# Attention stage of a two-layer decoder step: the order of the sync queue's first loads, and the pace of the page gathers

### What is the reference?

```
z_ts  = q_t . k_s / sqrt(64) + b_h
A[t,s] = sigmoid(z_ts) * prod_{s<j<t} (1 - sigmoid(z_tj)),  s < t strictly
out_t  = sum_s A[t,s] v_s
```

### Which lines change?

In SyncE's program the small operands of the new tokens move ahead of `load(0)`, and both gate loads move behind `load(1)`. On GpSimd, the first page gather also waits until the first keys and queries of pair 0 have landed, and the pace of the gathers is 5 pages in block 0 and one page for each block from then on.

```diff
             sync.dma_start(pages[:], pages_dram).then_inc(table_in, 16)
             sync.dma_start(row[:], page_rows_dram).then_inc(table_in, 16)
-            load(0)
-            load_gates(0)
             for dst, src in ((qn, win_dram[Q0 * P:(Q0 + NC) * P, WQ:]), (kn, k_dram[:, SEQ:])):
                 sync.dma_start(dst[:], by_chunk(src)).then_inc(sample_in, 16)
             sync.dma_start(vn[:], vb_dram[SEQ:, 0:SBW]).then_inc(sample_in, 16)
@@
             sync.dma_start(new_bias[:].rearrange("a (c r) -> a c r", c=NC)[:, :, 0:2 * TS],
                            bias_rows_dram.rearrange("(c r) a -> a c r", c=NC)).then_inc(rows_in, 16)
+            load(0)
             load(1)
-            load_gates(1)
+            for i in range(2):
+                load_gates(i)
             sync.dma_start(zn[:], by_chunk(win_dram[Z0 * P:(Z0 + NC) * P, WQ:])).then_inc(gates_in, 16)
@@
             pool.wait_ge(indexed, 1)
+            pool.wait_ge(k_first_in, 16)
+            pool.wait_ge(q_in[0], 16)
             fetched = 0
             for s in range(LAST + 1):
-                todo = min(NPAGE, NP + 2 * s if s < 2 * NP else 3 * NP + s - NP)
+                todo = min(NPAGE, NP + 1 + s)
                 while fetched < todo:
                     fetch(fetched)
                     fetched += 1
```

### What does the profiler show before the change?

How to read it: one execution, slowest core, us unless ns; L and a number is a source line. 1 busy time by engine, 2 the same in 40 slices (tenths; PEclk the granted TensorE clock), 3 DMA queues, 4 the chain that set the end, 5 groups by cost and what they waited for, 6 DMA issues and landing times. The chain is left out here.

```text
span 1288.0 us, 19106 instructions; the slowest of 8 cores (1261.0 to 1288.0 us)
## 1 busy us (share of the span) xinstructions
PE 1072.5 (83%) x7300; PEld 925.1 (72%) x7300; DVE 631.3 (49%) x1299; ACT 532.2 (41%) x1018; POOL 300.8 (23%) x302
## 2 busy tenths in 40 slices
PE   0999799969999999079999999476469995589996
PEld 0999699969898988045555555266368884589996
DVE  3885101223654455247666666325625442456663
ACT  4443101232645445236565656233335543344343
POOL 3441000002211110246666664400136000000000
PEclk9999899988999999589999999789679998798899
DMA  5452212351122110673636341037323421835441
GB/s 146 102 133 89 75 50 99 111 156 49 37 99 81 43 66 6 204 242 116 224 124 216 132 137 34 9 77 142 73 78 81 128 45 34 267 114 166 160 151 35
DMA packets 123125, 139.39 MB, mean 108 GB/s; under 512 B 38538, under 2 KB 98954, under 8 KB 121114
## 3 DMA queue, kind: packets, MB, share of 16 engines
q1 hardware_dynamic: 111082, 93.39, 25.8%
q0 software_dynamic: 9216, 33.56, 7.7%
q10 hardware_dynamic: 2736, 11.23, 2.5%
HBM read 113.05 MB, written 25.09 MB: 107 GB/s over the span
## 5 line engine op out<-in xcount | busy, mean ns | idle before, releaser
L273 PE MATMUL projg_acc<-xh,projg_w_hi 128*128 128x412 f32 (+2 forms) x352 | 124.1, 353 | 11.1 <-POOL projg_w_lo L307 11.1
L274 PE MATMUL projg_acc<-xl,projg_w_hi 128*128 128x412 f32 (+2 forms) x352 | 122.0, 346 | 0.0
L275 PE MATMUL projg_acc<-xh,projg_w_lo 128*128 128x412 f32 (+2 forms) x352 | 121.9, 346 | 0.0
L307 POOL TENSOR_TENSOR projg_w_lo<-projg_w_raw,projg_w_hi 128x1024 fp32r<-128x1024 f32 x12 | 37.9, 3157 | 325.9 <-ACT projg_w_hi L303 325.9
L787 POOL TENSOR_TENSOR attn_acc<-attn_acc,attn_sp 128x528 f32<-128x528 f32 (+1 forms) x60 | 78.5, 1309 | 79.7 <-DVE attn_sp L1122 74.9
L273 PE MATMUL proj_acc<-xh,proj_w_hi 128*128 128x412 f32 (+2 forms) x256 | 86.0, 336 | 11.7 <-DVE proj_w_lo L307 11.7
L814 PE MATMUL attn_z<-attn_sp,consts 128*128 128x264 f32 (+2 forms) x256 | 89.7, 432 | 0.0
L275 PE MATMUL proj_acc<-xh,proj_w_lo 128*128 128x412 f32 (+2 forms) x256 | 85.6, 335 | 0.0
L274 PE MATMUL proj_acc<-xl,proj_w_hi 128*128 128x412 f32 (+2 forms) x256 | 85.6, 334 | 0.0
L754 POOL DMA_INDIRECT attn_kvp<-in_pool,attn_index x64 | 65.3, 1020 | 73.8 <-DVE attn_index L1110 63.2
L273 PE MATMUL finish_acc<-finish_xn_hi,finish_w_hi 128*128 128x272 f32 x256 | 78.1, 305 | 4.9 <-DVE finish_xn_lo L1968 4.9
(11 more groups left out here) (311 smaller groups left out, 2724.9 us busy)
## 6 DMA issues: line engine op xcount, KB each, us to landing
finish_w_raw<-in_w_finish SPq DMA_DIRECT2D x48, 512.0 KB, 3.4
tmp_gdn_kv<-projg_y ACTq DMA_DIRECT2D x8, 1028.0 KB, 5.5
proj_w_raw<-in_w_proj SPq DMA_DIRECT2D x16, 512.0 KB, 4.9
gdn_kv<-tmp_gdn_kv SPq DMA_DIRECT2D x16, 512.0 KB, 4.9
rows_x<-in_x SPq DMA_DIRECT2D x15, 512.0 KB, 4.8
projg_w_raw<-in_w_gdn SPq DMA_DIRECT2D x12, 512.0 KB, 3.8
out_vb<-rows_out SPq DMA_DIRECT2D x16, 260.0 KB, 4.8
out_k<-proj_out SPq DMA_DIRECT2D x4, 1028.0 KB, 4.7
```

What stands on the lines that cost most here:

```text
L273: pe.matmul(out, w_hi(c), x_hi(c), start=(c == 0), stop=False)
L274: pe.matmul(out, w_hi(c), x_lo(c), start=False, stop=False)
L275: mm = pe.matmul(out, w_lo(c), x_hi(c), start=False, stop=(c == KC - 1))
L307: eng.tensor_tensor(self.lo[:, n % self.splits], self.raw[:, n % self.raws], self.hi[:, n % self.splits].bitcast(F32), ALU.subtract).then_ ...
```

### How long did it take before?

| | |
|---|---|
| median of 3 runs | 1287.25 us (1287.18 to 1292.15) |
| time of the profiled execution | 1289.86 us |
| its longest span (core 1) | 1288.0 us |
| shortest span (core 5) | 1261.0 us |
| PE busy on core 1 | 1072.5 us, 83% |
| DVE, ACT, POOL busy | 631.3, 532.2, 300.8 us |

### Faster or slower?

Change in run time: -0.88%.

| | before | after |
|---|---|---|
| median of 5 runs | 1289.8 us | 1277.3 us |
| range of the runs in the ratio | 1287.2 to 1292.2 | 1276.6 to 1279.6 |
| profiled execution, longest span | 1288.0 us (core 1) | 1274.8 us (core 1) |
| the wait of L1057 on core 1 | 13.86 us | none |

The ratio is 0.9912, with a 95% interval of 0.989 to 0.9935: about 11 us, 0.9%. Two further runs of the kernel before moved its median from 1287.25 to 1289.8 us; one of them (1338.8 us) was a slow run, and the ratio leaves such runs out. Run once more beside three other kernels, the change had 0.9911 (0.9877 to 0.9945).

The account below looks back on a forecast made before the run. Core 1 sets the time, with VectorE's 13.9 us wait for `new_bias` idling PE at the attention stage's start; -12.7 operands + 3.0 values + 1.0 clock + 0.3 gathers = -8.4 from 1287.25 gives 1278.8 us, range 1273 to 1286.5.

Parts of the forecast that it names:

- the main term: Attention stage's start: VectorE's 13.9 us wait for `new_bias` becomes 1.2 us, so 12.7 us go (8.6 to 13.9).
- the 3.0 us for the values: At `apply(0)`: TensorE waits 2 to 3.4 us for `v`, slowed by the gathers; 3.0 taken, ends 0 and 8.
- the clock's term: After the wait for values: a second short idle time lowers PE's clock again, costing 1.0 us (0 to 3).
- the sum: Core 1's terms together: -12.7 + 3.0 + 1.0 + 0.3 = -8.4 us.
- a late start: Values' pieces begin only after their issue at 538 and some 2 us more: 430 packets, another 1.4 us lost.
- that phase only moves forward with the work: PE's low clock (0.50) for some us after work resumes was taken to shift earlier with the work.
- Gates, GpSimd's waits, pace: Moved gates 0 us; GpSimd's waits 0 (0 to 0.5); fifth page in block 0 costs 0.3; later gathers hidden.
- rival 4: Slower: page gathers exceed their 16.5 us lead and stop TensorE in each of 15 groups; 1294 us; chance 0.06.
- Rival 2: Values are in on time at `apply(0)`, so only the first 12.7 - 0.3 count: 1274.9 us; chance 0.18.
- the page's rule: Each DMA engine takes 9 to 17 descriptors per queue turn, so values would be in before 552; not used in the forecast.
- Rival 1: Values take most back: an 8 us wait at `apply(0)` and 2 of clock leave 2.4 won, 1284.8 us; chance 0.14.

Follow-up runs that it names:

- the order alone: Only SyncE's new order on the kernel before; gathers keep the old pace and the first waits for the index alone; 0.9932, 8.7 us won.
- both experiments: Full change with each gate load behind its own pair's load: 0.9908; full change without GpSimd's two added waits: 0.9896, both against the kernel before.
- the repeat: The full change, unaltered, run once more beside three other kernels on the same chip; 0.9911 of the kernel before, stage 282.1 us.
- the second run with products: Full change plus unused TensorE unit-matrix products: 10 ahead of block 0, 16 in the idle time behind it, 4 in block 1; 0.9898 of the kernel before.

### Why was the prediction right?

The forecast was 1278.8 us, 8.4 under the median shown; measured were 1277.3 us and a gain of 8 to 14 us. The mechanism of the main term is what the runs show: the order alone takes the wait away, and so, for the most part, does holding back the gathers. That the number came so near is in part luck: the 3.0 us for the values didn't fall due on core 1, and the clock's term, set at 1.0, was 3.3. There the stage gained 12.4 - 3.3 = 9.1 us, where the sum said 8.4.

- **The operands' wait.** Forecast: 13.9 becomes 1.2 on core 1, 12.7 us won. It became 0 there, but L1057 came only 12.4 us earlier, since block 0's work ahead of it started later in the stage. The mean of the cores, 12.7 us, agrees by chance: it is a mean wait of 12.9 us that went altogether. The last issue was over 7.4 us after the stage's start, between the unhindered 5.1 and the 8.9 (538) that I took. The count of packets held: 1821 of them in the stretch where 1849 had been. The rate of 308 per us was too low for SyncE's queue by itself, which had 466 just before the gathers.
- **The values.** Forecast: TensorE waits 2 to 3.4 us, 3.0 in the sum. On core 1 it waited 0, on cores 5, 6 and 7 4.20, 2.73 and 0.47: 0.9 us on the mean. This term failed in size, not in kind. The one-for-one sharing is right (397 to 409 and 590 to 590 after the change, 962 to 968 with the order alone). Wrong was where the values stood when it began: I had 1327 packets left, or some 1760 with a late start. Core 1 had some 500 left, since its gathers' packets began only about 13.5 us after the stage's start and not at 12, and the queue ran at up to 400 per us until then. Core 5 had some 1460 left, since its first gather was issued ahead of its values, and waited 4.20 us. The forecast put all cores on one course where there are two.
- **The Trainium skill's rule** (DMA: Bandwidth & Descriptors, "Queues, rings and completion order") has each DMA engine go round its queues, a whole packet of several descriptors at a time. That they take turns agrees with every trace here. That several small pieces pass for each gathered row doesn't: where both queues have work, the counts are equal to about 3%, whether SyncE's pieces are mostly of 512 bytes (590 to 590 on core 5) or to a good part of 32 (641 to 635). For these loads the measurement decides.
- **The clock.** Forecast: 1.0 us, for a second fall during the wait for values, and "that phase only moves forward with the work". The second half of this failed. On core 1 the low clock lasted until after 553, L1059 to `apply(0)` took 14.5 us instead of 11.25, and the term was 3.3 us. Of the mean 2.5 us given back before `apply(0)`, 0.9 are waits for values and 1.4 are TensorE's own matmuls at the lower clock (5.03 against 6.42 us); the rest is a late L857 on core 3. Why the clock rises later is not shown. The fall I had foreseen came on cores 5 and 6, after their waits: core 5 had 0.90 from 550 to 553, and 0.60 in the next 5 us.
- **Gates, GpSimd's waits, pace.** Gates and waits were costed at nothing, and both experiments agree. The pace was costed as harmless; it in fact keeps some 5 us of stage on each core whose first gather is issued ahead of the values. The prediction counted it only inside the values' term ("7 pages under way") and didn't say what the old pace would have done. No group of pages was late: rival 4 didn't occur.
- **Rivals.** Rival 2 (values in time) is what five of eight cores did, and all eight in the repeat, so it had too small a chance; it did so without the page's rule, on the cores that issued their values ahead of the first gather. It was not worth its full 12.4 us because the clock took its share. Rival 1 is what the order alone comes near to on core 7.

### What carries over to other kernels?

When an engine waits for a tiny load, look first at what runs beside its queue and only then at what stands ahead of it: here holding back the page gathers by some 9 us won 9 us of time with the queue's order untouched, and the order won as much with the gathers untouched. After moving small loads ahead of a large one, pace the other queue's traffic so that the large one isn't starved in its turn, and look on every core at which of the two is issued first: a difference of half a microsecond there went with the difference between no wait and 4 us. Before a single stretch's packet rate goes into a forecast, see what else ran in it. And when a stall is removed at the start of a stage, ask whether TensorE's clock is up for the work that comes forward; count the low clock until a row shows it high, not for the time it took before.

### What did the runs show of the hardware that I had not expected?

- The rate of one queue in packets varies by a factor of 7 to 10 with what runs beside it: 540 per us with next to nothing (3238 in 6 us), 466 just before the gathers, 51 to 80 beside them (409, 590 and 641 in 8 us). Beside them it is one packet for each 4 KB row, whatever the size of its own.
- SyncE stood 20.46 us in the issue of two gate loads of 132 KB each, behind loads of many pieces, and this cost nothing, since only `zn`, first used at the stage's end, was issued behind them.
- The granted clock rose at different times after the same work: on core 0 of the repeat by 544 us, on core 4 only by 551, and 2.2 us of `apply(0)` went with it. Once up, it fell again after a stretch with 0.40 us of work in 4 us.
- An engine can stand still with nothing in the profile to hold it: VectorE for 2.8 us on core 4 of the repeat, and TensorE on core 7 of the second run with products, a start only every 0.85 us for some 4 us.
